# An out-projection tile moved into the first sampled sequence, and all tiles shifted by half a tile

### What does this kernel compute?

```python
# sampled sequences: differential attention over paged keys and values
k_past = cache_k[l][page_table].reshape(dbsz, past, N_HEADS, 2, HEAD_DIM)
v_past = cache_v[l][page_table].reshape(dbsz, past, N_HEADS, KV_DIM)
w = diff_weights(jnp.concatenate([s_past, s_new], axis=-1), lam)
o = (jnp.einsum('bhqk,bkhe->bqhe', w[..., :past], v_past)
     + jnp.einsum('bhqk,bkhe->bqhe', w[..., past:], v))
...
# prompt and sampled tokens: merge, out-projection, residual, norm, channel mixer
y_b = (rms_norm(o, lp['subln_g']) * (1.0 - lambda_init)).reshape(bsz, t, D_ATTN)
x = x + jnp.einsum('btd,de->bte', g_a * y_a + g_b * y_b, lp['w_out'])
h2 = rms_norm(x, lp['norm_ffn'])
up = jnp.einsum('btd,df->btf', h2, lp['w_up'])
up_c, new_ffn_buf = causal_dwconv(up, ffn_buf, lp['ffn_conv_w'], lp['ffn_conv_b'])
act = jax.nn.gelu(up_c[..., :D_FF]) * up_c[..., D_FF:]
x = x + jnp.einsum('btf,fd->btd', act, lp['w_down'])
```

### What does the change do?

Tile b of the out-projection is now worked in two halves: the first behind sequence b's first four value pages (in sequence 0 ahead of them), the second among the next sequence's scores and behind its predecessor's last pages. All eight prompt tiles go through `fill`; the second half of the eighth comes after the last sequence. The next merged tile is asked for at the head of each turn of the sync queue. The weights of the out-projection are loaded ahead of keys and values, in four pairs, and split in the order 0 to 7. The last sequence has buffers of its own for P and its output. In the heads' last turn the loads of keys 0 to 3 come later, and a states' transpose moves behind the last gate. In the mixer the six transposes of states in a group become one, with more and smaller stores.

```diff
 # sync queue
-            for n in range(NV):
-                load(0, n, ins["cache_v"], vr[:, n, :], c.v_in[n])
-            for n in range(4, NPAGES):
-                load(1, n, ins["cache_k"], k_raw[1][:, n, :], c.k_in[1][n // 2])
 ...
+            sp.wait_ge(c.st_out, 64 * (H + 1))
+            load_weights((0, 1))
 ...
+            load_weights((2, 3))
+            sp.wait_ge(c.whole_sems["mg_out"], 16 * (H + 1))
+            load_m(0)
+            load_weights((4, 5, 6, 7))
+            load_x(0)
+            for n in range(4, NPAGES):
+                load(1, n, ins["cache_k"], k_raw[1][:, n, :], c.k_in[1][n // 2])
             for n in range(NV):
                 load(0, n, ins["cache_v"], vr[:, n, :], c.v_in[n])
 ...
             for b in range(DEC_B):
 ...
-                if b > 0:
-                    load_m(b)
+                if b < LAST:
+                    load_m(b + 1)
                 load_keys(b + 2, (0, 1))
                 if b > 0:
                     load_values(b, (0, 1))
                     load_values(b, (2, 3))
-                load_keys(b + 2, (2, 3, 4, 5))
-                if 0 < b < LAST:
-                    load_x(b)
+                load_keys(b + 2, (2, 3))
+                if b < LAST - 1:
+                    load_x(b + 1)
+                load_keys(b + 2, (4, 5))
 ...
                 load_values(b, (4, 5))
                 load_values(b, (6, 7))
                 load_keys(b + 2, (6, 7))
 # TensorE
             scores(0, {})
             turn_weights(0)
+            fill(0, HALF)
             values(0, FIRST_HALF)
             for b in range(1, DEC_B):
-                t = b - 1
-                scores(b, AMONG if b > 1 else {})
+                scores(b, AMONG)
                 values(b - 1, SECOND_HALF)
-                fill(t, 8)
+                fill(b - 1, 8)
                 turn_weights(b)
-                if b == 1:
-                    fold_heads(b - 1)
-                    fill(t, 16)
+                fold_heads(b - 1)
+                if b < LAST:
                     values(b, FIRST_HALF)
-                    fill(t, HALF)
-                elif b < LAST:
-                    fill(t, 8)
-                    fold_heads(b - 1)
-                    fill(t, 16)
-                    values(b, FIRST_HALF)
+                    fill(b, HALF)
                 else:
-                    fill(t, 4)
-                    fold_heads(b - 1)
-                    fill(t, 4)
                     values(b, FIRST_HALF[0:2])
-                    fill(t, 8)
+                    fill(b, HALF // 2)
                     values(b, FIRST_HALF[2:4])
-                    fill(t, 8)
+                    fill(b, HALF // 2)
                     values(b, SECOND_HALF)
             turn(0)
             fold_heads(LAST)
-            out_tile(NIN, KS[0:4])
+            fill(LAST, HALF)
 ...
-            out_tile(NIN, KS[4:8])
             turn(2)
             turn(3)
-            out_tile(NT - 1, KS[0:4])
             turn(4)
-            out_tile(NT - 1, KS[4:8])
             turn(5)
+            out_tile(NT - 1, KS)
 # ScalarE, in each sequence
-                if b > 1:
-                    merged_high(b - 1)
                 if b < LAST:
                     queries(b + 1, (0, 1))
                 exps(b)
                 copy_o2(b - 1)
+                merged_high(b)
+                copy_weights(b)
 # GpSimd
             for b in range(1, DEC_B):
-                merged_low(b - 1)
                 new_weights(b)
+                merged_low(b)
 # mixer, TensorE
-                for i in range(2 * GF):
-                    l_ = pe.transpose(ps[0:NST, b + i % 2, 128 * (i // 2):128 * (i // 2 + 1)], stc[:, i, :],
-                                      c.ident[:, :])
-                l_.then_inc(st_t, 1)
+                pe.transpose(ps[0:2 * GF * NST, b, 0:128], stc[:, :, :].rearrange("p i s -> p (i s)"),
+                             c.ident[:, :]).then_inc(st_t, 1)
```

More of the change, by code:

```diff
@@ L654, in body @@
                 m = 0
-                for s in (TURN0 if first else TURN):
+                order = TURN0 if first else TURN
+                if last:
+                    order = [x for x in order if x not in (STATES_AT, ("P", GB, 2))]
+                    order[order.index(("P", GB, 1)) + 1:order.index(("P", GB, 1)) + 1] = [("P", GB, 2), STATES_AT]
+                for s in order:
                     if s == ("NT", 5):
@@ L673, in body @@
                             load_pages(done_last.index(s))
[L674 to L678, removed]
                         else:
@@ L696, in body @@
                         m += 1
+                        if last and s == ("TR", V_, 2):
+                            load_next_keys(range(2, 4))
                     if s == STATES_AT:
@@ L704, in body @@
                             at += n
+                        if last:
+                            sp.dma_start(c.sbias[:, :], c.sbias_dram.rearrange("a p n -> p (a n)"))\
+                              .then_inc(c.const_in, 16)
+                            sp.dma_start(c.sel[:, :], ins["pair_select"]).then_inc(c.const_in, 16)
+                            load_next_keys(range(0, 2))
                     if s == ("QK", 7) and not last:
@@ L971, in body @@
                         act.wait_ge(qlo_done, 3 * H)
-                        spread_queries(act, c, 0, (0, 1))
+                        spread_queries(act, c, 0, (0, 1, 2))
                 assert chain[0] == ACT_LINKS, ("ACT_LINKS", chain[0])
             turns(act, body)
-            spread_queries(act, c, 0, (2, 3))
+            spread_queries(act, c, 0, (3,))
             spread_new_queries(act, c, 0)
@@ L1257, in _ @@
             turns(dve, body)
-            turn_first(dve, c, c.k_first[6:8])
+            turn_first(dve, c, c.k_first[7:8])
         @block.tensor
@@ L1414 @@
 LAST = DEC_B - 1
-NIN = 7
-KS = (4, 5, 6, 7, 0, 1, 2, 3)
+NIN = 8
+KS = (0, 1, 2, 3, 4, 5, 6, 7)
 HALF = 3 * KT
@@ L1450, in turn_first @@
         dve.transpose(c.k0[:, n, :], c.k0[:, n, :]).then_inc(c.kt_done, 1)
-FIRST_KEYS = {("SB", 5): (0, 1), ("SB", 6): (1, 3), ("SS", 2): (3, 4), ("GAM",): (4, 5), ("FA",): (5, 6)}
+FIRST_KEYS = {("SB", 5): (0, 1), ("SB", 6): (1, 3), ("SS", 2): (3, 4), ("GAM",): (4, 5), ("FA",): (5, 7)}
 def sampled_and_out(nc, sb, sem, ins, outs, c):
@@ L1469, in sampled_and_out @@
     sel, p_new, zeros, qd, qn, sbias = c.sel, c.p_new, c.zeros, c.qd, c.qn, c.sbias
-    o2s = [sb("o2s", [128, 512], F32, 16384)] * LAST + [sb("o2s_last", [128, 512], F32, 194656)]
+    o2s = [sb("o2s", [128, 512], F32, 16384)] * LAST + [sb("o2s_last", [128, 512], F32, 73728)]
     C = sb("C", [128, NS], F32, 18720)
@@ L1475, in sampled_and_out @@
     pt_sb = sb("pt_sb", [128, NPAGES + 1, NS], F32, 33824)
-    P = sb("P", [128, NKEYS], F32, 194656)
+    Ps = [sb("P", [128, NKEYS], F32, 194656)] * LAST + [sb("P_last", [128, NKEYS], F32, 73728)]
     oT = sb("s_oT", [128, H, NS], F32, 198784)
@@ L1489, in sampled_and_out @@
     st = c.o_st
-    new_w = P[:, PAST:NKEYS]
     def strip(hf, n):
@@ L1525, in sampled_and_out @@
     chain = sem("s_chain")
-    ow_in = [sem("ow_in0"), sem("ow_in1")]
+    ow_in = [sem(f"ow_in{u}") for u in range(4)]
     whi_done = sem("ow_hi_done")
@@ L1563, in w_lo @@
         return w0_lo[k][:, :] if k < 4 else c.w1_lo[:, k - 4, :]
-    def bank_of(t):
-        return 0 if t == NIN else 2
     with nc.Block() as block:
@@ L1580, in new_weights @@
                 pool.wait_ge(exp_done, b + 1)
-                pool.tensor_copy(p_new[:, 0, DEC_T * b:DEC_T * (b + 1)], new_w).then_inc(pn_done, 1)
+                pool.tensor_copy(p_new[:, 0, DEC_T * b:DEC_T * (b + 1)], Ps[b][:, PAST:NKEYS]).then_inc(pn_done, 1)
             def weight_low(k):
@@ L1592, in merged_low @@
                     .then_inc(mplo_done, 1)
+            merged_low(0)
             new_weights(0)
@@ L1635, in load_x, with load_weights @@
                 sp.dma_start(c.x2[0:rows_of(t), t, :], src).then_inc(x_in[t], 16)
+            def load_weights(ks):
+                for k in ks:
+                    sp.dma_start(w_raw(k), c.w_out[:, k, :]).then_inc(ow_in[k // 2], 16)
+            sp.wait_ge(c.st_out, 64 * (H + 1))
+            load_weights((0, 1))
+            for u in range(2):
+                sp.wait_ge(c.rows_out[u], 64 * (H + 1))
+            load_weights((2, 3))
[5 more added lines that the diff above has]
+                load(1, n, ins["cache_k"], k_raw[1][:, n, :], c.k_in[1][n // 2])
             for n in range(NV):
                 load(0, n, ins["cache_v"], vr[:, n, :], c.v_in[n])
-            for n in range(4, NPAGES):
-                load(1, n, ins["cache_k"], k_raw[1][:, n, :], c.k_in[1][n // 2])
[L1641 to L1647, removed]
             for x in range(2):
                 sp.dma_start(vn_raw[NS * x:NS * (x + 1), :], v_new).then_inc(vn_in, 16)
-            for k in KS[4:8]:
-                sp.dma_start(w_raw(k), c.w_out[:, k, :]).then_inc(ow_in[0], 16)
-            load_x(0)
```

(122 more changed lines are left out.)

### What did one profiled run look like?

One profiled execution on the slowest core, in us unless ns is written; L12 is line 12 of the kernel. 1 busy time (PEld: TensorE's weight loads), 2 busy tenths in 40 slices (PEclk: granted clock), 3 DMA queues, 4 the chain that ended last, 5 costly groups with the idle time before them and its releaser, 6 DMA issues. The chain is left out here.

```text
span 1956.4 us, 37533 instructions
## 1 busy us (share of the span) xinstructions
PE 1894.3 (97%) x13152; PEld 1716.3 (88%) x13152; DVE 1277.0 (65%) x2835; ACT 875.2 (45%) x1693; POOL 36.4 (2%) x68
## 2 busy tenths in 40 slices
PE   6999999999999999859999999999999999999998
PEld 6999999999999999826666998989899999989896
DVE  6766767676767676864544784847576665748476
ACT  6766666665757575742343331313132222314133
POOL 0000000000000000011110000000000000000000
PEclk9999999999999999979999999999999999999999
DMA  6411212121211111298995220202021111202012
GB/s 202 156 56 51 64 48 65 48 65 49 63 51 55 57 53 62 95 385 338 379 343 173 64 65 23 76 8 71 20 66 33 55 44 36 62 23 76 20 37 103
DMA packets 165383, 182.92 MB, mean 93 GB/s; under 512 B 8965, under 2 KB 137509, under 8 KB 165269
## 3 DMA queue, kind: packets, MB, share of 16 engines
q1 hardware_dynamic: 164057, 180.72, 27.9%
q10 hardware_dynamic: 1212, 0.81, 0.1%
HBM read 162.56 MB, written 24.20 MB: 95 GB/s over the span
## 5 line engine op out<-in xcount | busy, mean ns | idle before, releaser
L1275 PE MATMUL ps<-h_hi,w_hi 128*128 128x384 f32 (+1 forms) x1152 | 386.5, 336 | 5.0 <-DVEq L989 3.4
L1275 PE MATMUL ps<-h_hi,w_lo 128*128 128x384 f32 (+1 forms) x1152 | 376.5, 327 | 0.0
L1275 PE MATMUL ps<-h_lo,w_hi 128*128 128x384 f32 (+1 forms) x1152 | 376.4, 327 | 0.0
L2406 PE MATMUL ps<-h_hi,f_w_hi 128*128 128x320 f32 (+1 forms) x1136 | 370.9, 326 | 0.8 <-PEq L1568 0.8
L2406 PE MATMUL ps<-h_hi,f_w_lo 128*128 128x320 f32 (+1 forms) x1136 | 370.5, 326 | 0.0
L2406 PE MATMUL ps<-h_lo,f_w_hi 128*128 128x320 f32 (+1 forms) x1136 | 370.3, 326 | 0.0
L2485 ACT ACTIVATE yc<-ps,f_prm 128x384 f32<-128x384 f32 x144 | 93.4, 653 | 560.8 <-PE ps L2406 396.7
L2386 PE MATMUL ps<-d_hi,act 128*128 128x512 f32 x816 | 257.1, 390 | 0.5 <-issue 0.5
L1275 PEld LDWEIGHTS ps<-h_hi,w_hi 128*128 128x128 f32 x1152 | 217.1, 188 | 9.1 <-issue 4.0
L1275 PEld LDWEIGHTS ps<-h_lo,w_hi 128*128 128x128 f32 x1152 | 217.1, 188 | 0.6
L1275 PEld LDWEIGHTS ps<-h_hi,w_lo 128*128 128x128 f32 x1152 | 216.7, 188 | 0.0
(11 more groups left out here) (306 smaller groups left out, 2900.4 us busy)
## 6 DMA issues: line engine op xcount, KB each, us to landing
k<-in_cache_k SPq DMA_DIRECT2D x64, 512.0 KB, 6.6
vr<-in_cache_v SPq DMA_DIRECT2D x64, 512.0 KB, 6.2
w_raw<-in_w_in SPq DMA_DIRECT2D x48, 512.0 KB, 3.9
f_raw<-in_w_up SPq DMA_DIRECT2D x48, 512.0 KB, 3.8
f_raw<-in_w_down SPq DMA_DIRECT2D x24, 512.0 KB, 3.6
bias<-bias_tiles_dram SPq DMA_DIRECT2D x8, 576.0 KB, 3.7
merged_dram<-mg SPq DMA_DIRECT2D x8, 544.0 KB, 2.7
w_raw<-in_w_out SPq DMA_DIRECT2D x8, 512.0 KB, 8.9
```

The costliest lines, as they stand in the source:

```text
L1275: last_ = pe.matmul(bank(s)[:, 0:n], w[:, W_SLOT[g], k, :], x[:, k, off:off + n], start=(k == 0 and i == 0), stop=(k == KT - 1 and i == 2))
L2406: l_ = pe.matmul(ps[:, e % 6, 0:n], w[:, p, k, :], x[:, k, off:off + n], start=(k == 0 and i == 0), stop=(k == KT - 1 and i == 2))
```

### How fast was the old version?

| | us |
|---|---|
| profiled execution, its own time | 1958.18 |
| its span in the trace | 1956.4 |
| TensorE busy | 1894.3 (97%) |
| VectorE busy | 1277.0 (65%) |
| ScalarE busy | 875.2 (45%) |
| GpSimd busy | 36.4 (2%) |
| a value page of 512 KB, from issue to landing (median) | 6.2 |

### What was expected?

TensorE was taken to bound the stretch from about 900 us to the end of the sampled attention. New idle time 61 us, plus 8 for the low clock, less 11 gained, made 58: 2018 us, 8 times in 10 between 1994 and 2042.

### Faster or slower?

Run time went up by 4.2%.

The kernel after takes 2043.32 us, the median of 4 runs (2037.18 to 2045.10), against 1959.33 us before in the same session: a ratio of 1.0419 with a 95% interval of 1.0406 to 1.0433, or 84.0 us more. The direction was forecast; the time is 1.3 us above the top of the range, which as a ratio to the time stated then (2042 to 1960.32, or 1.0417) lies inside the measured interval.

What follows compares the result with a forecast made beforehand.

Steps and rivals of the forecast that it cites:

- The pages are held back by the merged load: Sync queue between sequences: value pages come behind the next merged load, which waits for the split, some 5.5 us after the values' end.
- Only 4.4 us of work lie between the two halves of the values: TensorE behind each sequence: only 8 matmuls, weight transposes and fold remain before the next first half, about 4.4 us.
- 10.5 us of delay in sequences 1 to 5, 8 in the sixth, 1 in the last, and 8 us for the low clock: 69: Sampled attention: late value pages leave TensorE newly idle for 61 us in all; its low clock after idling adds 8 us.
- The start gives 7 us, the mixer a few: Out-projection work moved into sequence 0's idle time gains 7 us net; fewer state transposes gain a few, 11 us together.
- The stretch behind the last sequence: From the last sequence to the mixer's own loop: the prediction gave it no term and no size.
- The strongest way to the other side: Between sequences: value pages arrive while other work runs, no wait opens, the 11 us are kept, 1949 us; faster 0.12.

### Why was the prediction right in direction and too low?

The main cause of the 84.0 us is the order of loads on the sync queue: the change puts the load of the next merged tile ahead of the four value pages of a sequence, and that load waits until the current tile has been split, 5.7 us behind the end of the previous sequence's last values. With that load alone put behind the value pages the kernel took 1993.5 us instead of 2043.3, 49.8 us less.

A second cause overlaps with it: too little work lies between the two halves of the values. With the load left where the change puts it, 24 out-projection matmuls set ahead of the pages took 34.8 us off (2043.3 to 2008.5). So the order of loads costs 49.8 us with these matmuls behind the pages, and about 33 us with them ahead; the 33 is an estimate, 2008.5 less 9.2 for the end of the stage (last point below) less 1966.2 with all three edits.

The prediction, step by step:

- *The pages are held back by the merged load.* Right. In the kernel after the queue issues nothing for 12.8 us, then the merged load at 892.84, just as the split ends, and the value pages from 896.18 on. The split, ScalarE's rounding and GpSimd's subtraction, was put at 5.5 us behind the values and took 5.7. The Trainium skill, "DMA: Bandwidth & Descriptors", section "Anatomy of one DMA — SWDGE (gpsimd) path", says that DMA engines wait on no semaphore; the wait happens on the issuing sequencer before dispatch. The trace agrees: the sync queue stood 100.1 us in six waits for the split.
- *Only 4.4 us of work lie between the two halves of the values.* Right: 4.5 us in the trace. This shortness is the second cause. With the merged load out of the way and the tail of the stage as before, setting 24 matmuls ahead of the pages took another 18.2 us off (1984.3 to 1966.2 us), and the waits for pages fell to 0.3 us.
- *10.5 us of delay in sequences 1 to 5, 8 in the sixth, 1 in the last, and 8 us for the low clock: 69.* Right in kind, too small. Sequences 1 to 6 lost 78.2 us: 56.6 in waits ahead of the first half, and 21.6 because its 16 matmuls took 4.7 to 5.9 us instead of 1.9. The term that was mis-sized is the end of the first half: it was put near 17 us behind the previous values and came at 20.0 in sequence 1 (887.10 to 907.14). The seven loads from the merged tile to the fourth page were put at 5.5 us of issue, which is about the sum of their entries in the timeline (0.40, 1.42 and 3.63); with the gaps between them they took 7.0. And the last page's own matmuls stood in no term: the page was there at 18.2, and its four matmuls took 1.86 us more at the low clock. The 8 us for that clock were too many. The matmuls of the second to fourth page each waited for their page, so the clock lengthens only what follows the last page: 0.98 us at the full clock, 0.99 to 1.86 us in the six sequences, an estimate of some 3 us in all. The rest of the 21.6 is the pages' spacing.
- *The start gives 7 us, the mixer a few.* The mixer gave 3.9 us by the two traces, where one transpose of 108 rows replaces six of 18; no run has the old transposes alone. The first sequence took in 40 more matmuls, 9.3 us of work at 0.23 us each, and ended 5.4 us later, a net gain of 3.9. The sum set only three more transfers, 2 us, against those 9. In the trace the wait of 9.25 us for pages is gone, but TensorE stands 5.4 us there waiting for the low parts of the out-projection's weights, which stood in no term; no run took these waits away.
- *The stretch behind the last sequence.* This step failed by omission: it stood in no term of the sum, without a reason. The stretch became 10.8 us longer although 24 matmuls, 5.6 us, had left it. The sampled tokens' tile now runs in one piece just ahead of the mixer's first unit, so its norm is waited for (3.98 us), and the transposes ahead of it run without matmuls between them, with waits of 4.5, 1.0 and 0.4 us, at the low clock. With the tile back in two halves among the transposes the kernel was 9.2 us faster (1993.5 to 1984.3 us).

With all three edits together (merged load behind the pages, 24 matmuls ahead of them, the sampled tokens' tile as before) the kernel takes 1966.2 us against 1959.4, 6.7 us more. Its trace shows 7.5 us of waiting for the split of the merged tile in sequences 1 to 6, which the kernel before has once (1.6 us), and one wait of 4.5 us for normalized rows behind the last sequence, which the kernel before does not have. No run took these away, so this remainder is read from the trace and not shown.

The strongest way to the other side, that the pages would arrive while other work ran and no wait would open, fell: six waits of 7.4 to 10.5 us opened, since the work between the halves was the very thing that the change moved.

### What carries over to other kernels?

Where one queue issues all loads, read each load's wait as a wait of everything behind it: a load whose buffer comes free late belongs behind those that the next work needs. Before moving filler work, count what it was hiding; a ring buffer needs, between its last read and its next one, as much other work as a refill takes. Here, with the pages asked for early, 4.5 us of work were too few for four pages, and 24 matmuls (5.6 us) more were enough. A shift by half a step can change the order of loads and this work at once; then each has to be put back alone and both together, since what one of them costs depends on the other.

### What did the runs show of the hardware?

Four pages that come 1.3 us apart did not always cost the full clock. With waits of at most 1.5 us at them and TensorE busy before, the granted clock stayed at 1.00 in two of the three stretches looked at, and read 0.78 in the third:

```profile
892.20:898.80 6.60, 4.51 (x19) 0.77 (x18) 4.89 (x6) 3.23 (x14) 1.53 (x2) 1.00 1.00 361
921.50:929.10 7.60, 4.53 (x19) 0.82 (x18) 4.89 (x6) 3.20 (x14) 1.50 (x2) 1.00 1.04 395
952.20:959.90 7.70, 5.53 (x19) 0.94 (x18) 4.89 (x6) 3.21 (x14) 1.52 (x2) 0.78 1.04 384
```

These are windows of the kernel with the merged load put behind the pages, each from the fold to the end of a first half. After one wait of 9.8 us in the kernel after, the clock was 0.51 over the whole first half.

The low clock alone does not make a first half as long as it was in the kernel after. In the kernel before, the first half of sequence 0 ran at a granted clock of 0.54 with its pages in place, and its 16 matmuls took 3.46 us:

```profile
851.36 3.46 PE L1734 MATMUL ps<-vr,pt_sb 128*32 128x512 f32 x16 [0.80 <-ACT pt_sb L1891]
```

With pages that came one by one they took 5.79 us at 0.51. At the full clock, too, the first half ended 4.6 and 5.6 us late in the first two stretches above.
